# Query weights of a decoder trunk split by column blocks, with two of the four loads issued earlier and two later

### Which function is being tuned?

```python
for layer in range(DEPTH):                      # DEPTH = 2, D_MODEL = 2048
    if layer < N_A:
        mix = conformer_conv(h, ...)
    else:
        q = rope_partial((h @ w_q[bi] + b_q[bi]).reshape(B, L, N_HEADS, HEAD_DIM), pos)
        att = swa_with_sinks(q, k_sh, v_sh, sinks[bi])
        mix = att.reshape(B, L, N_HEADS * HEAD_DIM) @ w_o[bi] + b_o[bi]
    h = layer_norm(ALPHA * h + mix, ...)
    ffn = hier_moe(h, ...)                      # top 1 of 4 groups, top 2 of its 8 experts, EXPERT_FF = 256
    h = layer_norm(ALPHA * h + ffn, ...)
    if layer == N_A - 1:
        k_sh = rope_partial((h @ w_k + b_k).reshape(B, L, N_KV_HEADS, HEAD_DIM), pos)
        v_sh = (h @ w_v + b_v).reshape(B, L, N_KV_HEADS, HEAD_DIM)
```

### What does the change do?

The query weights are laid out in DRAM as four blocks of 512 columns, each with all 2048 input rows, and lie so in SBUF. The first two loads are issued after the scatters of the expert tiles at positions 46 and 47 (of 0 to 49), the other two after `sum_b` of row tile 1. TensorE waits for one load before each of blocks 1 to 4 of row tile 2.

```diff
-    wq_d = din("wq", [128, NJ * D])
+    wq_d = din("wq", [4, 128, NJ * 512])
...
             pool_weights(l, i + 1 + NSLOT)
             if l == 0 and i == N - NSLOT:
                 pool.dma_start(out=wkv[:].rearrange("p k m -> p (k m)"), in_=wkv_d[:, :]).then_inc(d_wkv.h, d_wkv.up('wkv', by=16))
-        if l == 0:
-            for q in range(4):
-                pool.dma_start(out=wqr[q][:].rearrange("p k m -> p (k m)"), in_=wq_d[:, 8192 * q:8192 * (q + 1)]).then_inc(d_wq[q].h, d_wq[q].up('wq', by=16))
+            if l == 0 and i > N - NSLOT and i < N - 2:
+                pool_wq(i - N + NSLOT - 1)
+
+    def pool_wq(q):
+
+        pool.dma_start(out=wqr[q][:].rearrange("p k m -> p (k m)"), in_=wq_d[q]).then_inc(d_wq[q].h, d_wq[q].up('wq', by=16))
...
-    wqr = [sb(f"wqr{q}", [128, 4, D], P0 + 16384 * q, BF16) for q in range(4)]
+    wqr = [sb(f"wqr{q}", [128, NJ, 512], P0 + 16384 * q, BF16) for q in range(4)]
...
-            if (i, b) == (2, 1):
-                for q in range(4):
-                    pe.wait_ge(d_wq[q].h, 16)
+            if i == 2 and b > 0:
+                pe.wait_ge(d_wq[b - 1].h, 16)
...
-                rhs = wkv[:, kc, :] if b == 0 else wqr[kc // 4][:, kc % 4, (b - 1) * 512:b * 512]
+                rhs = wkv[:, kc, :] if b == 0 else wqr[b - 1][:, kc, :]
...
     def pool_query():
+
+        pool.wait_ge(v_q.h, v_q.at('sum_b', 1))
+        pool_wq(2)
+        pool_wq(3)
         for i in range(2, NQ):
...
-    shared['wq'] = _w_rows(f('w_q')[0][:, perm])
+    shared['wq'] = _w_fm(f('w_q')[0][:, perm], 512)
```

### Where does the old version spend its time?

The page is one execution under the profiler, slowest core; times in us unless marked ns, Lnnn a source line. Parts: engine busy times, 40 slices in busy tenths (PEclk is TensorE's granted clock), DMA queues, the critical chain, the costliest instruction groups (busy, mean ns, idle before and its releaser), DMA issues.

```text
span 2712.6 us, 41388 instructions; the slowest of 8 cores (2664.1 to 2712.6 us)
## 1 busy us (share of the span) xinstructions
PE 1775.9 (65%) x15873; PEld 1219.1 (45%) x15873; DVE 1111.9 (41%) x1691; ACT 807.0 (30%) x1283; POOL 446.1 (16%) x542
## 2 busy tenths in 40 slices
PE   4999987995633565674338987689835566555420
PEld 3777763553432554553213433345524455444310
DVE  2666656665411121221255635544452122112169
ACT  1455555651211222222113336521212122222110
POOL 1000000002321233342000000000033233333000
PEclk8999998997767787888659995589968787788665
DMA  8899887767999999999675659479599899999656
GB/s 126 116 141 148 113 110 140 170 167 134 204 187 201 226 212 202 198 222 223 158 225 184 195 120 173 80 148 221 150 184 232 188 228 189 208 220 184 211 219 261
DMA packets 98529, 489.33 MB, mean 180 GB/s; under 512 B 40393, under 2 KB 40393, under 8 KB 48818
## 3 DMA queue, kind: packets, MB, share of 16 engines
q0 software_dynamic: 75664, 311.45, 65.8%
q1 hardware_dynamic: 22674, 175.24, 18.3%
HBM read 892.23 MB, written 195.80 MB: 401 GB/s over the span
## 4 chain that ended last, share of the span: by engine, by line
PE 48%; DMA 27%; DVE 9%; issue 6%; another core or an unknown queue 6%; ACT 4%; POOL 1%; DVEq 0%; ACTq 0%; SPq 0%; POOLq 0%
DMA wex<-w 20%; PE ps L639 10%; PE ps L1185 8%; PE ps L1400 6%; PE ps L388 5%; PE ps L392 5%; PE ps L1194 3%; PE ps L361 3%; PE ps L605 2%; DMA cq_yb<-ysc 2%; DMA wex<-wbf 2%; PE ps L594 1%; DMA wtap<-wtap 1%; DVE lnst L695 1%
## 5 line engine op out<-in xcount | busy, mean ns | idle before, releaser
L1185 PE MATMUL ps<-xT,wex 128*128 128x128 bf16 x6208 | 430.3, 239 | 437.4 <-DMA wex<-w 340.7
L1185 PEld LDWEIGHTS ps<-xT,wex 128*128 128x128 bf16 x6208 | 420.1, 109 | 469.2 <-issue 455.6
L1239 DVE TENSOR_TENSOR hid<-ps,sa 128x256 bf16<-128x256 f32 x97 | 41.2, 425 | 845.5 <-ACT sa L1214 820.8
L1214 ACT ACTIVATE sa<-ps 128x256 f32<-128x256 f32 x97 | 37.3, 384 | 825.9 <-PE ps L1185 825.9
L1276 POOL DMA_INDIRECT ysc<-y,g_idst x97 | 99.0, 1020 | 794.8 <-DVE y L1247 746.0
L1194 PE MATMUL ps<-wex,hid 128*128 128x512 bf16 x776 | 185.9, 383 | 49.9 <-DVE hid L1239 49.9
L448 DVE SCALAR_TENSOR_TENSOR yb<-ps,cf_sb,sg 32x300 bf16<-32x300 f32 x256 | 134.7, 526 | 142.0 <-ACT sg L426 139.2
L1247 DVE TENSOR_SCALAR y<-ps,g_gate 128x512 f32<-128x512 f32 x194 | 145.3, 751 | 85.6 <-PE ps L1194 75.0
L388 PE MATMUL ps<-hT,wsl 128*128 128x300 bf16 x1024 | 148.1, 300 | 18.8 <-DVE hT L306 12.1
L1222 ACT ACTIVATE y<-ps,g_gate 128x512 f32<-128x512 f32 x194 | 133.0, 687 | 65.9 <-PE ps L1194 64.3
L267 POOL DMA_DIRECT2D wbf<-w x48 | 25.1, 523 | 745.7 <-ACT hbq L1449 267.5
(11 more groups left out here) (231 smaller groups left out, 2519.2 us busy)
## 6 DMA issues: line engine op xcount, KB each, us to landing
wex<-w POOLq DMA_DIRECT2D x144, 1024.0 KB, 37.6
wbf<-w POOLq DMA_DIRECT2D x48, 1024.0 KB, 15.6
wex<-wbf SPq DMA_DIRECT2D x16, 3072.0 KB, 21.1
wsl<-win POOLq DMA_DIRECT2D x16, 1024.0 KB, 14.0
hres<-rt SPq DMA_DIRECT2D x16, 1024.0 KB, 12.2
cq_h<-hres SPq DMA_DIRECT2D x9, 1024.0 KB, 9.4
cq_ya<-ysc SPq DMA_DIRECT2D x9, 1024.0 KB, 6.4
cq_yb<-ysc SPq DMA_DIRECT2D x9, 1024.0 KB, 9.4
```

Of the source, the lines that this page charges most:

```text
L1185: m = pe.matmul(PH[:, c:c + 128], lhsT=w13[:, kc, c:c + 128], rhs=xT[l][i % 2][:, kc, :], start=(kc == 0), stop=(kc == NJ - 1))
```

### How fast was the old version?

| what | value |
|---|---|
| time, median of 3 runs | 2718.54 us |
| the profiled execution, its own time | 2713.65 us |
| its span, slowest core (core 0) | 2712.6 us |
| spans of the 8 cores | 2664.1 to 2712.6 us |
| PE busy | 1775.9 us (65%) |
| DVE busy | 1111.9 us (41%) |
| q0 (GpSimd's queue): MB, share of 16 DMA engines | 311.45, 65.8% |
| q1 (SyncE's queue): MB, share of 16 DMA engines | 175.24, 18.3% |
| chain that ended last | PE 48%, DMA 27%, DVE 9% |

### Faster or slower?

The edit saved 0.99% of the run time.

The changed kernel takes 2684.03 us (median of 6 runs) where the kernel before takes 2714.49 us (median of 6): ratio 0.9901, 95% interval [0.9884, 0.9918], some 27 us. Medians leave nothing out, the ratio leaves out runs that the chip disturbed. Timed again on another occasion the ratio was 0.9928 [0.9902, 0.9955]. The profiled execution took 2683.63 us with a span of 2682.5 us, which cores 0 and 4 share.

The account below looks back on a forecast made before the run. The prediction took DMA to bound the kernel between the last expert tiles and first row tiles. A 19 us gain, the 9 us delay already in it, less 2 us, gave net 17 us on core 0: 2702 us, range 2682 to 2720.

Parts of the forecast that it names:

- The main cause: Last expert tiles to first row tiles of the query stage: what counts is the order of the transfers.
- the split wait: Query weights in the query stage: waiting for them costs nothing, so splitting that wait brings nothing.
- The step that failed: Last expert tiles: the first query-weight load delays the expert tile by 9 us, nearly its whole length of 10.6 us.
- The wait that the forecast put at nothing: Landing of the last scatters before row tile 0: the prediction named no added wait there.
- the main term: Statistics of row tile 1 start near 1364 instead of 1383.5 us: 19 us gained, the 9 us delay included.
- The give-back: Last two loads run against the outputs of row tile 2, due about 20 us later: 2 us taken off.
- The slow case of the forecast: First load delays the last expert tile by 10.6 us, last two hold row tiles 2 and 3 by 20: about 2730 us.

### Why the prediction fell short

The forecast was 2702 us, some 17 us below the kernel before (0.6%); measured were 27 us (ratio 0.9901, [0.9884, 0.9918]), and in a second timing 0.9928 [0.9902, 0.9955]. The median of 2684.03 us lies inside the range of the forecast, at its fast end (2682 to 2720). The terms behind it came out differently. Some words first: the expert tiles count from position 0 to 49, and each ends with a scatter, which writes its output to DRAM; the row tiles are the blocks of rows that the query stage takes, 16 rows in row tile 0 and 128 in the others; a load is one of the four of the query weights, 2.1 MB each. The stage runs from the scatter of the expert tile at position 46 to the end of the query projection. Its times are means of eight cores, changes in us:

| part of the stage | forecast | measured |
|---|---|---|
| first early load delays the expert tile at position 47 | +9 | -1.2 |
| from that tile's scatter to the issue of the last | 0 | -1.9 |
| landing of the last scatters | 0 | +15.4 |
| landed scatters to the statistics of row tile 1 | -28 | -35.8 |
| row tiles 2 and 3 | +2 | -0.4 |
| rest of the stage | 0 | +1.1 |
| sum | -17 | -22.8 |

**The main cause was forecast.** The gain comes from the order of the transfers: query-weight loads no longer run against the gamma and beta rows and the expert outputs that the first row tiles wait for. From the landed scatters to the statistics of row tile 1 it took 64.3 and 64.5 us with four loads in that stretch, 46.6 and 45.8 us with two, and 28.0 to 28.6 us with none: some 9 us for each load. With two loads put off until after the sum of row tile 1, and the other two issued after the last scatter as before, the stage took 340.1 us instead of 356.4, and the kernel's ratio was 0.9956. With two loads moved up among the last expert tiles, and the others after the last scatter, it took 353.2 us, ratio 0.9968, because the late landing of the scatters gives most of the win back. With both it took 333.1 us: 16 and 3 of 23 us. The parts add up within the spread; of the 4 us between their sum and the whole, 3 lie between the scatters of positions 46 and 47, a stretch that varies by 2 us between kernels without any early load and by over 10 us between cores. The layout and the wait per block, alone, made 1.0003: the forecast that the split wait brings nothing was right.

**The step that failed: the first early load was to delay an expert tile by 9 us.** It delayed it by nothing: from the scatter of the tile at position 46 to that of position 47 it took 31.0 us against 32.2 before, and 31.2 to 33.3 in four other kernels with no early load. The DMA engines were full there (share 1.01 on core 0), and the forecast took that for a stretch where every added byte comes out of the tile's time. But the tile's weights come through SyncE's queue, and the new load stands at the end of GpSimd's. In the kernel before, that queue held work past the moment that counted: on core 0 the key and value weights, issued at 1263.10 us, landed 33.4 us later, at 1296.5, when the tile's weights had been there since 1291; on cores 1 to 4 it was 4 to 14 us between the two. The explanation that the traces suggest is that a longer backlog behind a queue that is busy anyhow takes nothing more from the other queue; a case in which GpSimd's queue would have run dry before the tile's weights landed was not run. The Trainium skill, page "DMA: Bandwidth & Descriptors", section "Queues, rings and completion order", says that each DMA engine takes turns between the queues that have work and takes one ring's descriptors in their order. The trace agrees: the tile's weights in the other queue landed no later, and the scatters only after the loads that were issued before them.

**The wait that the forecast put at nothing: the last scatters.** They are issued by GpSimd, behind the early loads, and VectorE and SyncE wait for all of them before row tile 0. From the last one's issue to landing it took 21.0 us instead of 5.6, and 20.5 to 21.5 in each of three profiles with early loads against 5.2 to 5.7 in the four with none and nothing in their place. That the early loads cause the wait is thus shown. On core 4 the second early load, issued at 1276.43 us, landed 32.8 us later at 1309.2, and SyncE, released by the scatters, went on 2.7 us after it; on the eight cores it was 2.7 to 3.9 us. The nearly empty scatter of position 48 took 21.2 us to land on core 0 where it had taken 2.1, while a 128 KB load of SyncE's queue, issued 1.4 us before it, took 7.0 us where it had taken 3.1: the place behind the loads in the queue counts. But the engines were also full: a 1 MB load of SyncE's queue, issued at about the same time, went from 5.4 to 17.7 us. With 4.2 MB of other transfers put on SyncE's queue instead, the scatters took 7.5 us, but on six of eight cores these transfers had landed before the last scatter was issued, and on the two others it took 10.6 and 11.4 us. So how the 15.4 us divide between the place in the queue and the full engines stays open. It was luck that this and the 9 us that did not come are of like size: a delay of the right order was forecast, at the wrong place and by the wrong mechanism.

**The size of the main term.** The path from the landed scatters to the statistics of row tile 1 was forecast to shrink from 60 to some 31 us, from the slowest core's trace alone. That core went from 59.9 to 29.1 us, so there the term was right. But six of the others had 65 to 67 us there, and went to 27.4 to 29.4: the mean fell by 35.8 us. The forecast also said that the other cores are less full and may gain less. That was wrong: over the window of time in which core 0 is in that stretch (1319 to 1383 us) their DMA shares are 0.73 to 0.89, but they are at another point of their work then, and over their own stretch the share is 0.95 to 0.99 on every core.

**The give-back.** 2 us were taken off for the last two loads against row tile 2. Its second output did arrive later, and VectorE waited 3.97 us for it on core 0, but it still waited 3.62 us for the results of row tile 1's block 0 after that, so nothing was lost: 21.0 us between the statistics of row tiles 1 and 2, against 21.3. On core 0 no block of row tile 2 waited for its weights, as forecast. With all four loads put there, 22.7 us were lost at row tile 3, whose outputs VectorE waited for, 18.2 and 12.2 us on one core; that gave back all that the free scatters had won, and the stage took 339.7 us. The slow case of the forecast, 20 us lost at row tiles 2 and 3, is thus about the cost of four late loads and not of two. Its time of 2730 us was also added up wrongly: it takes off the full 10.6 us of delay from a gain of 19 us that already has 9 of them in it, and its own terms give some 2721 us.

Outside the stage the means did not move (mean span and stage both 22.8 us less). That the slowest core's time fell by some 27 us in the first timing, and by about 20 in the second, is spread between runs that was not traced to a cause. Two of the 23 us, between the scatter of the tile at position 47 and the issue of the last, 13.7 against 15.6 us, appear in each kernel with early loads and in none without; the cause stays open.

### What carries over to other kernels?

Look at a transfer in two ways: what it takes from the others while it runs, and what stands behind it in its own queue. A prefetch placed into idle DMA time can still delay everything small and urgent that the same queue issues after it, here the last scatters (21 us to land instead of 5.6); ask what the next stage waits for from that queue. And read "full engines" queue by queue: here an added load cost the other queue's transfer nothing, and its own queue was busy until after that transfer ended in any case.

Bytes that are needed last belong after the small transfers that start the stage, up to the room that the stage has: here two loads of 2.1 MB were free beside the projection, four were not.

### What did the runs show of the hardware?

A load of 2.1 MB (as bf16, from fp32) on GpSimd's queue takes about 10.6 us of all 16 DMA engines (12.48 MB in 33.2% of 190 us), while SyncE's plain transfers moved 22.41 MB in 32.5% of the same window, 363 GB/s against 198. The Trainium skill, "DMA: Bandwidth & Descriptors", section "Anatomy of one DMA — SWDGE (gpsimd) path", gives 2.0 us plus the bytes over 436 GB/s; as an estimate from it that is 6.8 us for the bytes written and 11.6 us for the fp32 bytes read; the measured 10.6 us lies nearer the second.

While such loads ran, transfers of the other queue stretched strongly: the gamma row (1 MB) took 25.7 us to land before and 6.3 us after on core 0, the beta row 37.9 and 8.6 us. The last scatters, which landed in 5.6 us with an empty queue before them, took 21 us behind two loads. A nearly empty scatter, 2.1 us by itself, took 21.2 us behind them on core 0.
